# The last expert's rows are stored from ScalarE's queue instead of GpSimd's

## The chip, the cores and the metric

The kernel runs on one core of a Trainium2 chip. The metric is the device time of one execution in microseconds; before the change it is 2595.93 us, the median of three runs.

## The reference

The reference runs two transformer blocks over 256 tokens of width 1024, all in float32. The first block has two layers: attention with three branches beside a convolution, then a dense feed-forward layer (layer 0) or a mixture of experts (layer 1). The second block works on the result and on 256 context tokens: adaptive modulation, two attention mixers, and feed-forward layers. What matters here is the mixture of experts at the end of the first block, cut to its core:

```python
def moe_swiglu(h, router, wg, wu, wd):
    logits = (xt @ router).astype(jnp.float32)
    top_logit, top_e = lax.top_k(logits, TOP_K)      # TOP_K = 2 of 8 experts
    gate = jax.nn.softmax(top_logit, axis=-1)
    ...
    ys = lax.map(expert_block, (xs, blk_e)).reshape(n_slots, d)
    ys = ys * slot_gate[:, None].astype(ys.dtype)
    out = jax.ops.segment_sum(ys, slot_tok, num_segments=n_tok + 1)[:n_tok]
    return out.reshape(b, s, d)
```

Each token's row is the sum of the outputs of its two experts, weighted by its gates, and `x + moe` is the input of the second block.

## The kernel before

The kernel is written engine by engine: the program of each engine (SyncE, called SP in the profile; GpSimd, POOL; TensorE, PE; ScalarE, ACT; VectorE, DVE) stands in its own function, in the order in which it runs, and engines wait for each other on semaphores that are counted. Weights stream from HBM through a ring of six slots of 1 MB, and in the experts through four more buffers; SP issues nearly all of these loads, in one order, each when the slot's last use is signalled.

The eight experts are run one after the other, sorted by how many tokens they have: five heavy ones (up to 96 tokens) in a loop, then three light ones (up to 64). For each, TensorE makes gate and up products, ScalarE and VectorE the activation, and TensorE the down product, which for a light expert ends in one bank of `pacc`: 64 rows of 1024 numbers, laid out as two halves of 512 columns on partitions 0 to 63 and 64 to 127. At the end of a light expert (`light`, L2413 to L2415) ScalarE waits for TensorE (`y_done`) and for the buffer (`y_free`), and copies the bank to `ysum`, which the profile calls `chunks`. GpSimd (L957 to L974) waits for the copy (`y_copied`), stores the two halves to `expert_rows` in HBM with two transfers (L968), waits until they have landed (`y_written`) and frees the buffer. At the last expert it issues, between store and wait, `load_gates`: a load of one row of gates, broadcast to all partitions, into `gateb` (L945).

After the last expert GpSimd gathers each token's two rows from `expert_rows` with four indirect transfers of 128 rows (L979), two for each half of the tokens. VectorE adds them to the tokens (`add_rows`, L3307 to L3315); it then needs the context tokens (loaded by SP, L840, into `xc`) and `gateb` for the context's sum (`context_gated`, L3853 and L3858), scales the context's rows and the tokens' rows for the next normalisation (L2564), and TensorE transposes those (L1095). Meanwhile TensorE runs `context_out` (L1691, L1700), the context's output product, in whose middle it waits for the scaled rows. ScalarE's next work behind the copy is `norm_stats`: a table load with one small operation (L2190), and then the squares of the tokens that VectorE has made (L2198).

SP's loads at this place are, in this order: the last expert's down weights, four tiles of `in_swa_w_o`, two tiles of `in_swa_w_qkv` (L853), the context (L840), four more tiles of `in_swa_w_qkv`. SP and ScalarE have hardware queues of their own (`q1` and `q10` in the profile), and GpSimd's transfers go through a software queue (`q0`).

Of the kernel before, what the change touches and what calls it, by code (L numbers as in the profile page):

```python
# [49 lines left out]
NE = 8  # L50
CAP = 96
LIGHT_CAP = 64
HEAVY = 5
STEP = 32
GROUPS_OF = (3,) * HEAVY + (2,) * (NE - HEAVY)
FIRST_GROUP = tuple(sum(GROUPS_OF[:p]) for p in range(NE + 1))
# [94 lines left out]
def rows(a, off, dims):  # L151

    return bass.AP(tensor=a.tensor, offset=a.offset + off, ap=dims)
# [87 lines left out]
def beside_phase(e, phase):  # L241

    return [step for m in sorted(BESIDE.get(e, {})) if min(m // 8, 4) == phase for step in beside(e, m)]
# [49 lines left out]
def build(nc, a, out):  # L293
    ctx = ExitStack()
    with ctx:
# [3 lines left out]
        def sem(name):  # L299
            return ctx.enter_context(nc.semaphore(name))  # L300
# [53 lines left out]
        heads_ready = sem("heads_ready")  # L354
        sums_taken = sem("sums_taken")
        banks_left = sem("banks_left")
        root_in = sem("root_in")
        picked = sem("picked")
        slots_written = sem("slots_written")
# [9 lines left out]
        y_copied = sem("y_copied")  # L369
        y_shifted = sem("y_shifted")  # L370
        y_ready = sem("y_ready")
        y_written = sem("y_written")
# [129 lines left out]
        expert_rows = nc.dram_tensor("expert_rows", [SLOT_ROWS, D], F32, kind="Internal").ap()  # L502
# [55 lines left out]
        ysum = chunks[:, :].rearrange("p (h n) -> p h n", h=2)  # L558
# [226 lines left out]
        def gates_in(transfers):  # L785

            return 16 * transfers
# [40 lines left out]
        def _(sp):  # L828
# [35 lines left out]
            def expert_tile(n, e):  # L864

                tile = moe_plan[n]
                i = moe_place(n)
                _, kind, half, c, _ = tile
                if kind == "c":
                    src = col_tile(W["swa_w_qkv_2"][0], 256 * c)[0]  # L870
                elif kind == "d":
                    src = moe_down[bass.ds(e * FF1 + 2 * P * c, 2 * P), :].rearrange("(p k) n -> p k n", k=2)
                else:
                    f0 = HALVES[half][0]
                    src = (moe_gate if kind == "g" else moe_up)[bass.ds(e * D + P * c, P), f0:f0 + moe_width(tile)]
                sp.wait_ge(slot_free[i], moe_use[n] + 1)
                sp.dma_start(moe_view(tile), src).then_inc(tile_loaded[i], 16)
# [38 lines left out]
        def _(pool):  # L916
# [26 lines left out]
            def load_gates(dst, i, j, s):  # L943

                pool.dma_start(dst.rearrange("p (k n) -> p k n", k=8), rows(mod_rows_out, (2 * (48 * i + 8 * j) + s) * P, [[0, P], [2 * P, 8], [1, P]]))\  # L945
                    .then_inc(rpb_and_gates_moved, 16)

            written = 0
            for e in range(NE):
                if e == HEAVY + 1:  # L950
                    pool.wait_ge(gates_ready, 2)
                    pool.dma_start(mod_rows_out.rearrange("l c s n -> (c s) l n"),
                                   mod_rows_in.rearrange("r (l n) -> r l n", l=2)).then_inc(rpb_and_gates_moved, 16)
                    pool.wait_ge(rpb_and_gates_moved, gates_in(MODS_OUT))
                    load_gates(wv[:, 1, :], 0, 5, 1)
                o = STEP * FIRST_GROUP[e]
                pool.wait_ge(y_copied, e + 1)  # L957
                if e < HEAVY:
                    pool.dma_start(expert_rows[o:o + CAP, 0:512], ysum[0:CAP, 0, :]).then_inc(y_written, 16)
                    pool.dma_start(expert_rows[o:o + 32, 512:1024], ysum[96:128, 0, :]).then_inc(y_written, 16)  # L960
                    pool.wait_ge(y_ready, e + 1)
                    for g in (1, 2):
                        pool.dma_start(expert_rows[o + 32 * g:o + 32 * g + 32, 512:1024],
                                       ysum[64 * (g - 1):64 * (g - 1) + 32, 1, :]).then_inc(y_written, 16)
                    written += 64
                else:
                    for h in range(2):
                        pool.dma_start(expert_rows[o:o + LIGHT_CAP, 512 * h:512 * h + 512],  # L968
                                       ysum[LIGHT_CAP * h:LIGHT_CAP * h + LIGHT_CAP, 0, :]).then_inc(y_written, 16)
                    written += 32  # L970
                if e == NE - 1:
                    load_gates(gateb[:, :], 0, 2, 1)
                pool.wait_ge(y_written, written)
                pool.sem_inc(y_free, 1)  # L974
            pool.wait_ge(rows_wanted, 2)
# [1206 lines left out]
        def _(act):  # L2182
# [161 lines left out]
            def experts():  # L2344
# [20 lines left out]
                def context_step(step):  # L2365

                    if step == "raw":
                        norm_stats(raw_tokens, aside=probT[:, :])
                    elif step[0] == "c" and step[2] == "b" and int(step[1]) < FIRST_VALUE[0]:
                        head_squares()  # L2370
                    elif step[0] == "s":
                        i = int(step[1])
                        if i < 8:
                            act.wait_ge(shifted, due("shifted"))
                            for j in range(4):
                                act.activation(context_prob[:, j * S:j * S + S], context_prob[:, j * S:j * S + S], ACT.Exp,
                                               scale=-1.0, bias=den[:, 8 + (i % 4) * 4 + j:9 + (i % 4) * 4 + j],
                                               accum_out=den[:, 24 + (i % 4) * 4 + j:25 + (i % 4) * 4 + j])\
                                    .then_inc(exp_done, 1)
                            v = den[:, 40 + (i % 4) * 4:44 + (i % 4) * 4]  # L2380
                            act.activation(v, v, ACT.Exp).then_inc(exp_done, 1)
                        if i:
                            act.wait_ge(output_done, due("output_done"))
                            act.activation(context_shares, pada[:, S:2 * S], ACT.Copy).then_inc(shares_copied, 1)
                    elif step[0] == "t":
                        act.wait_ge(odd_filled, due("odd_filled"))
                        act.activation(context_probT[:, 512:1024], pt[1][:, :], ACT.Copy).then_inc(odd_copied, 1)
                        act.wait_ge(odd_copied, due("odd_copied"))
                        act.sem_inc(turn_free[2], 1)
                        act.sem_inc(probT_odd, 1)  # L2390

                def light(e):
                    before = 2 * FIRST_GROUP[e]
                    gone = 0
                    for half in range(2):
                        for phase in (0,) if half == 0 else (1, 2):
                            for step in beside_phase(e, phase):
                                context_step(step)
                        for k in (2 * half, 2 * half + 1):
                            act.wait_ge(gate_filled, before + (k + 1))  # L2400
                            if k >= 2:
                                act.wait_ge(act_made, before + (k - 1))
                            w = HALVES[half][1]
                            act.activation(gated[:, k % 2, 0:w], gate_bank[k % 2][:, 0:w], ACT.Silu).then_inc(gate_taken, 1)
                        for j in range(HALVES[half][1] // P * 2):
                            gone += 1
                            act.wait_ge(wide_filled, e * 14 + gone)
                            act.activation(stage, stage, ACT.Silu).then_inc(wide_taken, 1)
                            act.wait_ge(wide_taken, e * 14 + gone)
                    for phase in (3, 4):  # L2410
                        for step in beside_phase(e, phase):
                            context_step(step)
                    act.wait_ge(y_done, HEAVY + e + 1)  # L2413
                    act.wait_ge(y_free, e + 1)
                    act.activation(ysum[:, 0, :], down_main, ACT.Copy).then_inc(y_copied, 1)  # L2415
# [2 lines left out]
                    expert(e, e * 6, 3, e * 2)  # L2418
                for e in range(HEAVY, NE):
                    light(e)  # L2420

            act.wait_ge(x_or_odd_bias, 16)
            act.wait_ge(vector_setup, CLEARED)
# [91 lines left out]
        def _(ve):  # L2515
# [376 lines left out]
            def ffn_sum(dst, gates=None, apart=None):  # L2892
                f = group0[0] - 1
                n0, _, _, _, groups = ffn_plan[f]
                part = DOWN_PARTS * f
                first, u2, u4, u3 = [probT[:, 512 * j:512 * j + 512] for j in range(4)]
# [1047 lines left out]
```

## Time and profile before

| | us |
|---|---|
| runs | 2590.73, 2595.93, 2596.52 |
| median | 2595.93 |
| profiled execution, its own time | 2590.9 |
| its span, first to last instruction | 2589.0 |
| TensorE busy | 2487.2 |
| VectorE busy | 1160.4 |
| ScalarE busy | 446.6 |
| GpSimd busy | 112.6 |

Outside the span of the profiled execution lie 1.9 us. Its own time is 5.0 us under the median of the three runs. A timeline gives each instruction's start from the beginning of the span, its length, and in brackets how long its engine had been idle and who released it. A DMA's row on its engine is the issue alone; when the data has landed is told by the view of the DMA issues. Engines are named PE, DVE, ACT, POOL and SP; a trailing q means the engine's queue or sequencer.

### The profile page before, as it was taken

The page shows a single profiled execution, that of the slowest core. Times are in us where ns is not written, and L with a number is a line of the kernel's source. Part 1 is how long each engine was busy: PE and PEld are TensorE (multiplying, and loading weights), DVE is VectorE, ACT ScalarE, POOL GpSimd, SP SyncE. Part 2 cuts the span into 40 slices and gives each one's busy share as a digit, 9 for nine tenths or more (in the row PEclk, how much of TensorE's full clock was granted, in tenths as well). Part 3 has the DMA queues.
Part 4 walks back from the last instruction along what each step waited for, and adds up shares of the span by engine and source line. Part 5 has one row for each costly group of instructions (what it writes and reads, how often), then busy time and mean ns, then how long its engine had stood idle before and what let it go on. Part 6 is the DMA issues. An engine that isn't in the chain of part 4 may idle for free.

```text
span 2589.0 us, 45188 instructions
## 1 busy us (share of the span) xinstructions
PE 2487.2 (96%) x19099; PEld 1617.8 (62%) x19099; DVE 1160.4 (45%) x2748; ACT 446.6 (17%) x1000; POOL 112.6 (4%) x143
## 2 busy tenths in 40 slices
PE   7899999999999999999999997999999999999998
PEld 6659984765444343443433335997459958876993
DVE  5746675664210110102102216567656665354676
ACT  2231000223111010111112221000331001032000
POOL 1000000000100000000000010110100000040001
PEclk9999999999999999999999999999999999999999
DMA  7656544877999999999999994865315553232542
GB/s 226 214 196 212 169 174 162 267 249 260 334 423 423 410 415 418 405 421 406 409 419 419 423 416 152 169 213 174 119 59 170 165 177 98 98 98 88 174 165 96
DMA packets 245051, 652.67 MB, mean 252 GB/s; under 512 B 19897, under 2 KB 159553, under 8 KB 214000
## 3 DMA queue, kind: packets, MB, share of 16 engines
q1 hardware_dynamic: 236832, 625.37, 64.3%
q0 software_dynamic: 7344, 22.97, 3.6%
q8 instruction: 153, 2.51, 0.4%
q10 hardware_dynamic: 672, 1.41, 0.1%
q14 instruction: 50, 0.41, 0.0%
HBM read 636.92 MB, written 12.78 MB: 251 GB/s over the span
## 4 chain that ended last, share of the span: by engine, by line
PE 83%; DMA 9%; DVE 6%; issue 1%; ACT 1%; SPq 1%; DVEq 0%; POOL 0%; ACTq 0%; POOLq 0%
PE pacc L1443 15%; PE pacc L1525 9%; PE pt L1123 8%; PE pt L1443 6%; PE pacc L1481 6%; PE pacc L1552 5%; PE pt L1525 5%; PE pt L1481 3%; DMA ring<-in_moe_w_gate 3%; PE po L1525 3%; PE pada L1568 2%; PE pacc L1380 2%; PE pt L1420 2%; PE pt L2099 2%; PE pacc L1190 2%; DMA biasb<-in_moe_w_down 2%
## 5 line engine op out<-in xcount | busy, mean ns | idle before, releaser
L1525 PE MATMUL pacc<-ring,bigc 128*32 128x384 f32 (+1 forms) x1624 | 164.3, 541 | 7.7 <-DMA ring<-in_moe_w_gate 4.7
L1443 PE MATMUL pacc<-probT,prob 128*128 128x128 f32 x1440 | 170.9, 275 | 0.7 <-issue 0.7
L1443 PEld LDWEIGHTS pacc<-probT,prob 128*128 128x128 f32 x1440 | 165.7, 192 | 0.9 <-issue 0.9
L1552 PE MATMUL pacc<-ring,bigc 128*32 128x512 f32 x1376 | 163.6, 593 | 1.6 <-DMA ring<-in_moe_w_down 1.2
L1123 PE MATMUL pt<-ring,hT 128*128 128x256 f32 x704 | 158.4, 384 | 1.9 <-DVEq L2538 1.4
L3164 DVE TENSOR_TENSOR gateb<-kT,pt 128x512 f32<-128x512 f32 (+1 forms) x20 | 12.4, 621 | 328.2 <-PE pt L1525 327.8
L1123 PEld LDWEIGHTS pt<-ring,hT 128*128 128x128 f32 x704 | 134.3, 193 | 24.3 <-issue 5.5
L1481 PE MATMUL pacc<-prob,chunks 128*128 128x512 f32 x282 | 135.7, 592 | 0.0
L2816 DVE TENSOR_TENSOR prob<-ring 128x512 f32<-128x512 f32 x86 | 59.5, 692 | 158.9 <-PE pacc L1443 106.0
L1525 PEld LDWEIGHTS pacc<-ring,bigc 128*32 128x32 f32 x1624 | 56.3, 110 | 104.5 <-issue 81.3
L1552 PEld LDWEIGHTS pacc<-ring,bigc 128*32 128x32 f32 x1376 | 49.7, 110 | 97.1 <-issue 87.1
L1481 PEld LDWEIGHTS pacc<-prob,chunks 128*128 128x128 f32 x282 | 53.6, 190 | 67.4 <-issue 67.4
L2276 ACT ACTIVATE prob<-prob,den 128x512 f32<-128x512 f32 (+2 forms) x128 | 73.9, 578 | 107.1 <-DVEq L2705 103.7
L1123 PE MATMUL pt<-ring,prob 128*128 128x256 f32 x384 | 84.2, 379 | 0.0
L1525 PE MATMUL pt<-ring,bigc 128*32 128x384 f32 (+1 forms) x800 | 83.6, 528 | 0.0
L1123 PEld LDWEIGHTS pt<-ring,prob 128*128 128x128 f32 x384 | 72.6, 190 | 9.7
L3181 DVE COPY work<-pada 32x512 f32<-32x512 f32 x10 | 6.9, 689 | 157.9 <-PE pada L1568 157.7
L3451 DVE SCALAR_TENSOR_TENSOR bigc<-big,convw,bigc 128x256 f32<-128x256 f32 x180 | 73.8, 479 | 3.9 <-DVE prob L3504 0.5
L1525 PE MATMUL pacc<-prob,bigc 128*32 128x512 f32 (+1 forms) x720 | 73.1, 541 | 1.9 <-DMA prob<-in_moe_w_gate 1.7
L1525 PE MATMUL po<-ring,bigc 128*32 128x384 f32 (+1 forms) x632 | 74.8, 536 | 0.0
L1443 PE MATMUL pt<-probT,prob 128*128 128x128 f32 x624 | 73.9, 275 | 0.0
L1443 PEld LDWEIGHTS pt<-probT,prob 128*128 128x128 f32 x624 | 71.8, 192 | 0.0
(549 smaller groups left out, 4187.3 us busy)
## 6 DMA issues: line engine op xcount, KB each, us to landing
ring<-in_moe_w_down SPq DMA_DIRECT2D x86, 1024.0 KB, 12.6
ring<-in_w_gate_up SPq DMA_DIRECT2D x66, 1024.0 KB, 5.1
ring<-in_w_ada SPq DMA_DIRECT2D x48, 1024.0 KB, 5.5
ring<-in_moe_w_up SPq DMA_DIRECT2D x34, 1024.0 KB, 17.0
ring<-in_moe_w_up SPq DMA_DIRECT2D x45, 768.0 KB, 10.9
ring<-in_w_down SPq DMA_DIRECT2D x33, 1024.0 KB, 4.8
ring<-in_moe_w_gate SPq DMA_DIRECT2D x32, 1024.0 KB, 17.4
ring<-in_moe_w_gate SPq DMA_DIRECT2D x35, 768.0 KB, 16.1
```

Of the source, the lines that this page charges most:

```text
L1123: ins = pe.matmul(t[:, q * 256:q * 256 + n], src[:, k, q * P:q * P + P], w[:, k, 0:n], start=(k == 0), stop=(k == KC - 1))
L1190: ins = pe.matmul(pacc[:, o:o + b.nk], qTv[base:base + HD, qc, b.qt * P:b.qt * P + P], attention_view(b, j), start=True, stop=True)
L1380: ins = pe.matmul(pacc[:, o:o + 512], src[:, kc, q * P:q * P + P], w[:, k, h * 512:h * 512 + 512], start=(kc == 0), stop=(kc == KC - 1))
L1420: ins = pe.matmul(pt[cc][:, j * S + lo:j * S + lo + P], tiles[j][:, k, cc * P:cc * P + P], half(k, q), start=(k == 0), stop=(k == KC - 1))
L1443: ins = pe.matmul(bank_[:, o:o + P], left(k), right(k), start=(k == 0), stop=(k == 3))
L1481: ins = pe.matmul(down_bank[m][:, 0:512], left[m], right[m], start=(g == 0), stop=(g == groups - 1), skip_group_check=True)
L1525: ins = pe.matmul(into[32 * j:32 * j + 32, 0:w].rearrange("p (t n) -> p t n", n=2 * 32), rows_of[:, kc, 32 * g:32 * g + 32], strip_columns ...
L1552: ins = pe.matmul(down_main[32 * j:32 * j + 32, :], made[:, 2 * t + k, 32 * g:32 * g + 32], w[:, k, 512 * h:512 * h + 512], start=(t == k ...
L1568: ins = pe.matmul(down_rest[32 * j:32 * j + 32, :], actT[:, 2 * t + k, 32 * g:32 * g + 32], w[:, k, 512:1024], start=(t == 0), stop=last, ...
L2276: act.activation(prob[:, o:o + b.nk], prob[:, o:o + b.nk], ACT.Exp, scale=-1.0, bias=den[:, 8 + (i % 4) * 4 + j:9 + (i % 4) * 4 + j], accu ...
L2816: go(ve.tensor_tensor(s1, a21, a22, ALU.add))
L3451: go(ve.scalar_tensor_tensor(out=y[:, cc, :], in0=src, scalar=wk, in1=y[:, cc, :], op0=ALU.mult, op1=ALU.add))
```

## The change

The two stores of the last expert's rows move from GpSimd's program to ScalarE's. ScalarE waits until its own copy is done and issues them on its queue, with a new semaphore, `last_written`. GpSimd, which at this expert only loads the gates now, waits on that semaphore before it frees the buffer and gathers. The stores of the other seven experts stay.

```diff
+        last_written = sem("last_written")
...
                 else:
-                    for h in range(2):
-                        pool.dma_start(expert_rows[o:o + LIGHT_CAP, 512 * h:512 * h + 512],
-                                       ysum[LIGHT_CAP * h:LIGHT_CAP * h + LIGHT_CAP, 0, :]).then_inc(y_written, 16)
-                    written += 32
+                    if e < NE - 1:
+                        for h in range(2):
+                            pool.dma_start(expert_rows[o:o + LIGHT_CAP, 512 * h:512 * h + 512],
+                                           ysum[LIGHT_CAP * h:LIGHT_CAP * h + LIGHT_CAP, 0, :]).then_inc(y_written, 16)
+                        written += 32
                 if e == NE - 1:
                     load_gates(gateb[:, :], 0, 2, 1)
+                    pool.wait_ge(last_written, 32)
                 pool.wait_ge(y_written, written)
                 pool.sem_inc(y_free, 1)
...
                 for e in range(HEAVY, NE):
                     light(e)
+                act.wait_ge(y_copied, NE)
+                o = STEP * FIRST_GROUP[NE - 1]
+                for h in range(2):
+                    act.dma_start(expert_rows[o:o + LIGHT_CAP, 512 * h:512 * h + 512],
+                                  ysum[LIGHT_CAP * h:LIGHT_CAP * h + LIGHT_CAP, 0, :]).then_inc(last_written, 16)
```

On GpSimd the place is the end of the last expert. Its rows before are the two stores of the last light expert, the gates' load, and the first of the gathers with the work on the bias table behind them; in brackets stand the semaphores that a row waits for:

```order
L968 DMA expert_rows<-chunks 64x512 [waits y_written,y_copied]
L968 DMA expert_rows<-chunks 64x512
L945 DMA gateb<-mod_rows_out 128x8x128
L979 DMA kT<-expert_rows,top_i 128x1024 [waits y_written,rows_wanted]
L979 DMA kT<-expert_rows,top_i 128x1024 x3
L983 MEMSET biasb 16x889 [waits slot_free7,rpb_and_gates_moved]
```

and now:

```order
L970 DMA expert_rows<-chunks 64x512 [waits y_copied]
L970 DMA expert_rows<-chunks 64x512
L946 DMA gateb<-mod_rows_out 128x8x128 [waits y_written,y_copied]
L982 DMA kT<-expert_rows,top_i 128x1024 [waits last_written,y_written,rows_wanted]
L982 DMA kT<-expert_rows,top_i 128x1024 x3
L986 MEMSET biasb 16x889 [waits slot_free7,rpb_and_gates_moved]
```

The two stores are gone, the gates' load has taken over the wait for the copy, and the first gather waits on `last_written` as well.

On ScalarE the place is the copy of the last expert's rows. Before (`chunks<-pacc` is the copy; the rows behind it are `norm_stats`):

```order
L2387 ACTIVATE work<-pt 128x512 [waits odd_filled]
L2384 ACTIVATE qT<-pada 128x256 [waits odd_copied,output_done]
L2415 ACTIVATE chunks<-pacc 128x512 [waits y_free,y_done]
L2190 ACT_TABLE_LOAD
L2190 ACTIVATE scrap<-scrap 128x1
L2198 ACTIVATE prob,den<-x 128x1024 [waits x_ready]
```

and now:

```order
L2390 ACTIVATE work<-pt 128x512 [waits odd_filled]
L2387 ACTIVATE qT<-pada 128x256 [waits odd_copied,output_done]
L2418 ACTIVATE chunks<-pacc 128x512 [waits y_free,y_done]
L2427 DMA expert_rows<-chunks 64x512 [waits y_copied]
L2427 DMA expert_rows<-chunks 64x512
L2193 ACT_TABLE_LOAD
L2193 ACTIVATE scrap<-scrap 128x1
L2201 ACTIVATE prob,den<-x 128x1024 [waits x_ready]
```

The two stores stand right behind the copy and ahead of the table load.

## Rows read from the trace of the kernel before

**Rows 1.** page, busy time of an engine, share of the span, instructions

```profile
PE 2487.2 (96%) x19099; PEld 1617.8 (62%) x19099; DVE 1160.4 (45%) x2748; ACT 446.6 (17%) x1000; POOL 112.6 (4%) x143
```

**Rows 2.** timeline of PE; start, length, engine, operation, count, idle before and releaser

```profile
1567.66 1.97 PE L1095 MATMUL pacc<-const,qT 128*128 128x128 f32 x8 [7.85 <-DVE qT L2564]
...
1577.48 1.04 PE L1095 MATMUL pacc<-const,qT 128*128 128x128 f32 x8
```

**Rows 3.** two windows: busy by engine, then PEclk, the granted clock of TensorE

```profile
1559.80:1567.66 7.86, 0.01 (x2) 0.01 (x1) 7.03 (x9) 2.02 (x7) 3.26 (x1) 0.83 0.77 256
1567.66:1572.33 4.67, 4.67 (x13) 2.95 (x13) 3.85 (x12) 0.00 (x0) 0.00 (x0) 0.56 0.00 0
```

**Rows 4.** chain of waits, 1520 to 1600: start, length, what

```profile
1539.13 0.28 issue
...
1539.94 5.72 DMA expert_rows<-chunks
1545.70 0.79 issue
...
1550.37 9.89 DMA kT<-expert_rows,top_i
```

**Rows 5.** timeline of DVE behind the gathers

```profile
1556.14 2.61 DVE L3313 SCALAR_TENSOR_TENSOR x<-kT,logit,x 128x1024 f32<-128x1024 f32 x2 [20.29 <-DMA kT<-expert_rows,top_i]
1560.28 3.15 DVE L3313 SCALAR_TENSOR_TENSOR x<-kT,logit,x 128x1024 f32<-128x1024 f32 x2 [1.53 <-DMA kT<-expert_rows,top_i]
...
1564.20 1.22 DVE L3853 TENSOR_TENSOR kT<-pacc,gateb 128x1024 f32<-128x1024 f32 x1
```

**Rows 6.** DMA queues in 1539:1540 (first row) and 1543:1544: packets, MB, share

```profile
q1 hardware_dynamic: 105, 0.40, 99.8%
...
q0 software_dynamic: 48, 0.14, 35.9%
```

**Rows 7.** timeline of POOL behind the last expert's copy

```profile
1539.42 1.05 POOL L968 DMA_DIRECT2D expert_rows<-chunks  x2 [104.73 <-ACT chunks L2415]
1540.46 0.93 POOL L945 DMA_DIRECT2D gateb<-mod_rows_out  x1
1546.49 1.03 POOL L979 DMA_INDIRECT kT<-expert_rows,top_i  x1 [5.10 <-DMA expert_rows<-chunks]
```

**Rows 8.** timeline of SP's queue, 1540 to 1546

```profile
1533.78 11.29 SPq L853 DMA_DIRECT2D ring<-in_swa_w_qkv  x1
1545.12 3.48 SPq L840 DMA_DIRECT2D xc<-in_ctx  x1
```

**Rows 9.** DMA issues, 1500 to 1570: count, KB each, us from issue to landing

```profile
xc<-in_ctx SPq DMA_DIRECT2D x1, 1024.0 KB, 16.7
gateb<-mod_rows_out POOLq DMA_DIRECT2D x1, 512.0 KB, 8.2
```

**Rows 10.** timelines of SP's and ACT's queues at the kernel's start

```profile
0.76 0.45 SPq L853 DMA_DIRECT2D ring<-in_w_in  x1
...
0.76 0.50 ACTq L2184 DMA_DIRECT2D x<-in_x  x1
```

**Rows 11.** timeline of ACT around the copy of the last expert's rows

```profile
1538.53 0.60 ACT L2415 ACTIVATE chunks<-pacc 128x512 f32<-128x512 f32 x1 [3.21 <-PE pacc L1552]
1539.14 1.28 ACT L2190 ACT_TABLE_LOAD   x1
...
1558.84 1.06 ACT L2198 ACTIVATE prob<-x 128x1024 f32<-128x1024 f32 x1 [18.20 <-DVEq L3315]
```

**Rows 12.** DMA issues of the whole kernel

```profile
biasb<-skew_scratch POOLq DMA_DIRECT2D x48, 64.0 KB, 2.4
...
biasb<-skew_scratch SPq DMA_DIRECT2D x16, 64.0 KB, 2.6
...
out<-x ACTq DMA_DIRECT2D x1, 256.0 KB, 2.0
...
slot_rows<-qT,top_i POOLq DMA_INDIRECT x4, 4.8
```

## Prediction

> **What bounds the kernel now.** I read the page's busy times first: TensorE is busy for 96% of the span [rows 1], so time is saved only where TensorE waits, or where the chain that it waits for gets shorter. Next I read TensorE's timeline around the place of the change. Behind the last expert there is one idle stretch of 7.85 us, until 1567.66, and what ends it is VectorE's scaling of the token rows [rows 2]. So in this place the chain over the expert's rows, not TensorE, sets the end. The same two rows show what the idle stretch costs besides: eight transposes behind it take 1.97 us, the same eight ten microseconds later 1.04. The windows agree: the granted clock is 0.83 in the mean over the idle stretch and 0.56 over the 4.67 us behind it [rows 3], so most of that work runs at 1.2 GHz and not at 2.4.
>
> Third, the chain of waits through this stretch [rows 4]. ScalarE's copy ends at 1539.13. GpSimd takes 0.28 us to start; the landing of its second store takes 5.72 us from 1539.94 on, so it lands at 1545.66; 0.79 us later the first gather is issued; and from the last gather's issue at 1550.37 the landing takes 9.89 us, to 1560.26. VectorE then adds the rows of the first half (from 1556.14) and of the second (from 1560.28), and takes up the context's sum at 1564.20 [rows 5]. A microsecond taken off between 1539.13 and 1546.49 is therefore worth up to one at the end, as TensorE's idle stretch is 7.85 us long and everything behind it hangs on TensorE and VectorE.
>
> Last, the DMA views. The engines are full here: between 1539 and 1540 only SP's queue moves data, at 99.8% of the 16 engines, although GpSimd has issued its store; its queue's first packets are seen between 1543 and 1544 [rows 6]. GpSimd's stores start at 1539.42 [rows 7], so their data waits more than 3 us. SP itself stands in an issue: its second load of the query weights is issued at 1533.78 and the issue alone takes 11.29 us, to 1545.07, then the context's takes 3.48 [rows 8].
>
> **The change, part by part.**
>
> *Removed from GpSimd:* two issues, 1.05 us together [rows 7]. They stood ahead of the load of the gates, which moves up by that and is not on the chain: it landed 8.2 us after its issue at 1540.46, at 1548.7, and is first read at 1564.20 [rows 5, 7, 9]. Cost nothing; it has 15 us of cover. It moves ahead of nothing that the chain needs, as the gathers stand behind it on GpSimd's queue before and after.
>
> *Added to ScalarE:* a wait on its own copy and two issues. I charge the wait with the 0.28 us that GpSimd needed [rows 4] (0 would be the other end), and each issue with 0.50, what an issue on ScalarE's queue took at the kernel's start [rows 10]. Stores start at 1539.42 and 1539.92. Behind them on ScalarE stand a table load, one small operation, and then nothing until 1558.84, 18.2 us of idle time [rows 11]; a microsecond there is covered. If the cover went, the squares at 1558.84 would be late; that takes an issue that lasts more than 16 us.
>
> *Changed: the queue of the store.* No row of this kernel shows a store of ScalarE's beside a full SP queue, so its landing is bounded from both sides: 2.0 us, what the output store of twice the size took on ScalarE's queue with the engines nearly empty [rows 12], and 5.72, what the same bytes took at this moment on GpSimd's queue [rows 4]. In between lies the whole gain: the second store lands at 1539.92 plus that, against 1545.66, so the gain is 3.7 us at one end and 0.0 at the other. I take 5.2 us. It is much nearer to the second row, because that row has the same bytes, destination and moment, and because over 3 of its 5.72 us passed before a byte moved [rows 6], while SP's queue had the engines: a wait that a newcomer on any queue has. That hardware queues are not quicker as such is seen in the bias loads: 2.4 us from GpSimd, 2.6 from SP [rows 12]. I take off the half microsecond for GpSimd's work on the descriptors (1.05 us for two, [rows 7]). The sum is 1539.92 + 5.2 = 1545.1, a gain of 0.5 us.
>
> The Trainium skill ("DMA: Bandwidth & Descriptors", section "Latency and other measured facts") puts the first byte at about 0.6 us on a hardware queue and 1 us on the software one; an estimate by that page alone would be a gain of 0.4 us. This trace has over 3 us to the first packet instead.
>
> *Changed: GpSimd's wait.* One more wait, on the new semaphore, ahead of the old one, which has then long been satisfied. Behind it on GpSimd stand the four gathers and the bias work, as before; the 0.79 us from landing to gather stays.
>
> *What is late next.* If the gathers came much earlier, VectorE would wait for the context, which lands 16.7 us after its issue at 1545.12, at 1561.8 [rows 8, 9]. It is needed at 1564.20, so 2.4 us is the most that passes through.
>
> *Sum.* 0.5 us off the profiled execution: 2590.9 - 0.5 = 2590.4. The median of the three runs before is 2595.93, 5.0 above that execution; against the median I forecast 2595.4.
>
> **The rivals.**
>
> *A. ScalarE's issue stands behind SP's.* Both queues are hardware queues, and at 1539.42 SP is in the middle of an issue that ends at 1545.07 [rows 8]. If the part that makes descriptors serves one at a time, the first store is issued at 1545.07 and the second at once or behind the context's issue of 3.48 us: 1545.6 or 1549.1. With 5.2 us to landing and 0.79 to the gather, the gathers start at 1551.6 or 1555.1, 5.1 to 8.6 us late. In full that would be the loss. But the engines would have cleared SP's backlog meanwhile, and indirect transfers landed in 4.8 us elsewhere [rows 12] and not 9.89, which gives back up to 5.1. So the loss lies between 0 and 8.6; I take 4, and the time is 2599.9. It decides from the point at which ScalarE's issue row is longer than about 1 us. For it: 11.29 us of issue are a queue that is full, and the move goes from a queue that doesn't share SP's generator to one that may. Against it: at 0.76 SP and ScalarE issued at the same time, in 0.45 and 0.50 us [rows 10]; the two overlap wholly, though neither met a full queue there. The Trainium skill speaks for this rival ("Perfetto Trace Analysis", section on the HWDGE DMA instruction): the generator is shared by its two sequencers and locked for one until all its descriptors are made, and that wait is inside the reported issue. By that rule the time is this rival's.
>
> *B. The store is as quick as on empty engines.* Landing after 2.0 us gives 3.7, of which 2.4 pass before the context is late; a shorter idle stretch may give back the 0.9 us of slow transposes [rows 2]. That is 3.3 us: 2592.6. Against it: rows 6, a full set of engines.
>
> *C. The store was not what the gathers waited for.* Then nothing moves: 2595.9. The chain names the store as the last releaser, and GpSimd idles 5.10 us for it [rows 7]; little speaks for this.
>
> **How the numbers follow.** Forecast 0.50, A 0.33, B 0.12, C 0.05. About 0.3% of 2596 us, 7.8 us, is what a measurement of this kernel can tell from no change (the three runs alone spread over 5.8). Forecast, B and C lie inside; of A only its far end lies outside, so slower gets 0.06, and faster 0.03 for a gain beyond every cap above. The range goes from B with some of the spread of the runs, 2589.5, to A with 6 us of loss, 2602.0.
>
> **What would show it.** Right: ScalarE's two store rows start by 1539.5 and take some 0.4 to 0.5 us each, GpSimd's first gather starts 0.5 us nearer to the copy's end, and the idle stretch of TensorE shrinks by as much. Step by step: the copy's end to the first issue at most 0.28 us; the second store's issue to landing near 5.2. A is right if a store row lasts microseconds and ends with SP's long issue, and the gather starts more than 5 us later behind the copy. B is right if landing takes 2 us and VectorE waits for the context at the sum of 1564.20. My prediction is wrong if the total moves by more than 7.8 us, or if the stretch from the copy's end to the first gather, 7.36 us now, changes by more than 2 either way.

## The result, and the profile after

| | before | after |
|---|---|---|
| median of 22 runs each, us | 2592.1 | 2596.42 |
| range of the runs, us | 2588.11 to 2599.57 | 2591.33 to 2602.11 |
| span of the profiled execution, us | 2589.0 | 2594.5 |
| copy's end to landing of the second store, us | 6.53 | 9.15 |
| copy's end to first gather, us | 7.36 | 10.01 |
| copy's end to TensorE's restart, us | 28.53 | 30.63 |

The changed kernel takes 1.0015 times as long, with a 95% interval of 1.0008 to 1.0021: 3.9 us more, between 2.1 and 5.4. That is less than 0.3%, and the forecast time of 2595.4 us is near, but the sign is wrong: 0.5 us was to be gained. That the time is near is luck: the forecast started from 2595.93 us, the median of three runs, and the median of 22 runs before is 2592.1.

First, that the change does what it says. The page's part on DMA queues, packets and MB in front, has for GpSimd's queue (q0) and ScalarE's (q10):

```profile
q0 software_dynamic: 7248, 22.71, 3.5%
q10 hardware_dynamic: 832, 1.67, 0.2%
```

On the page of before these were 7344 packets and 672. The same 0.26 MB is 96 packets on GpSimd's queue and 160 on ScalarE's.

TensorE's timeline after, the rows that answer to [rows 2], and the window of the idle stretch, which answers to the first of [rows 3] (PEclk is the third number from the end):

```profile
1573.22 1.97 PE L1098 MATMUL pacc<-const,qT 128*128 128x128 f32 x8 [9.94 <-DVE qT L2572]
...
1583.07 1.04 PE L1098 MATMUL pacc<-const,qT 128*128 128x128 f32 x8
```

```profile
1563.28:1573.22 9.94, 0.00 (x1) 0.00 (x0) 9.04 (x11) 2.98 (x7) 3.33 (x1) 0.70 0.61 199
```

The idle stretch grew from 7.85 to 9.94 us. The granted clock sank lower on the average of the stretch (0.70, before 0.83), but the transposes behind it cost the same 1.97 us as before, so the clock adds nothing here.

The chain of waits after, from the copy on, answers to [rows 4]:

```profile
1541.99 0.61 ACT chunks L2418
1542.60 0.02 issue
1542.62 0.51 ACTq L2427
1543.13 0.04 issue
1543.17 8.57 DMA expert_rows<-chunks
...
1551.81 0.79 issue
1552.60 1.03 POOL kT L982
...
1556.46 9.36 DMA kT<-expert_rows,top_i
```

Read against [rows 4] it gives the account. Start of the first store behind the copy's end: 0.03 us, before 0.28. Landing of the second store: 8.57 us from the start of its issue, before 5.72. Landing to gather: 0.79, unchanged. Landing of the last gather: 9.36, before 9.89. The store lands 2.62 us later behind the copy, the gathers give back about 0.5, and TensorE restarts 2.10 us later.

The copy itself ended at 1542.59 in this execution and at 1539.13 in that of before. Those 3.46 us arose upstream of everything that the change touches, and they are a scatter of executions: in the five kernels below in which the store stays on GpSimd's queue the copy ends between 1540.83 and 1545.95. So 3.46 + 2.10 = 5.56 us account for the 5.5 us between the two spans, and only the 2.10 belong to the change. They are the low end of the measured interval; up to 3.3 us above them, if they are real, have no place in these two traces. From here on I compare stretches that start at the copy's end.

ScalarE and SP after, the rows that answer to [rows 11] and [rows 8]:

```profile
1541.99 0.60 ACT L2418 ACTIVATE chunks<-pacc 128x512 f32<-128x512 f32 x1 [3.21 <-PE pacc L1555]
1542.62 1.22 ACTq L2427 DMA_DIRECT2D expert_rows<-chunks  x2
1543.86 1.28 ACT L2193 ACT_TABLE_LOAD   x1 [1.28 <-issue]
```

```profile
1537.23 11.33 SPq L854 DMA_DIRECT2D ring<-in_swa_w_qkv  x1
1548.62 3.44 SPq L841 DMA_DIRECT2D xc<-in_ctx  x1
```

ScalarE's two issues take 1.22 us together, the first 0.51 by the chain, from 1542.62 to 1543.84, while SP stands in an issue from 1537.23 to 1548.56. What is late is the landing. The DMA queues in two windows of 1 us, 1546 to 1547 and 1548 to 1549 (packets, MB, share of the 16 engines), answer to [rows 6]:

```profile
q1 hardware_dynamic: 150, 0.30, 79.6%
q10 hardware_dynamic: 47, 0.09, 25.2%
```

```profile
q0 software_dynamic: 49, 0.20, 54.0%
q1 hardware_dynamic: 45, 0.09, 25.3%
q10 hardware_dynamic: 45, 0.08, 22.2%
```

ScalarE's first packets come in the window that begins at 1546, 3.4 to 4.4 us after the issue; GpSimd's before came 3.6 to 4.6 us after theirs [rows 6, 7]. In these two traces a newcomer waits about as long on either queue. In the second window a third queue has joined: q0, which at this moment carries only the gates' load. Packets are served nearly one for one, 49, 45 and 45, and the packets of the gates' load are the largest, so it takes 54% of the engines. GpSimd's row says when it was issued, and the view of the issues when things landed:

```profile
1542.88 0.93 POOL L946 DMA_DIRECT2D gateb<-mod_rows_out  x1 [104.72 <-ACT chunks L2418]
```

```profile
gateb<-mod_rows_out POOLq DMA_DIRECT2D x1, 512.0 KB, 9.3
expert_rows<-chunks ACTq DMA_DIRECT2D x2, 128.0 KB, 7.5
```

The 7.5 is the median of the two stores: the first lands 6.5 us after its issue, the second 8.6 (before 5.3 and 5.7). The gathers wait for the second.

Before, the gates' load stood behind the stores in one queue [rows 7]. Now it is issued 0.29 us behind the copy's end and runs beside them.

### The profile page after: what moved, and what is told of

Read it like the earlier page. It is cut to its first block, busy times and chain, and to the rows that moved or that the text cites. A ratio compares the mean times of both kernels' runs of the same rounds, so it can differ in the third digit from the quotient of the medians.

```text
span 2594.5 us, 45188 instructions
## 1 busy us (share of the span) xinstructions
PE 2488.5 (96%) x19099; PEld 1620.1 (62%) x19099; DVE 1160.5 (45%) x2748; ACT 446.5 (17%) x1000; POOL 110.9 (4%) x141
## 4 chain that ended last, share of the span: by engine, by line
PE 82%; DMA 9%; DVE 6%; issue 1%; SPq 1%; ACT 1%; DVEq 0%; ACTq 0%; POOL 0%; POOLq 0%
PE pacc L1446 15%; PE pacc L1528 9%; PE pt L1126 8%; PE pt L1446 6%; PE pacc L1484 6%; PE pacc L1555 5%; PE pt L1528 5%; PE pt L1484 3%; DMA ring<-in_moe_w_gate 3%; PE po L1528 3%; PE pada L1571 2%; PE pacc L1383 2%; PE pt L1423 2%; PE pacc L1193 2%; DMA biasb<-in_moe_w_down 2%; PE po L1484 1%
```

## The experiments

The question was why the landing takes 3 us more. The theories: the *neighbour* (the gates' load now competes), the *generator* (SP's issues delay the making of ScalarE's descriptors, the single orders that the DMA engines work off; a mild form of rival A), the *packets* (160 take more turns than 96), and the *queue itself*. The table has what each kernel of the study gave. Each stretch starts at the copy's end of its own trace, in us; the time ratio is that against the kernel before, where it was timed.

| kernel | landing | first gather | TensorE restarts | time ratio, 95% |
|---|---|---|---|---|
| before | 6.53 | 7.36 | 28.53 | 1 |
| after | 9.15 | 10.01 | 30.63 | 1.0015 (1.0008 to 1.0021) |
| e8, after once more | 9.34 | 10.19 | 30.74 | |
| e1, after, gates early | 8.13 | 8.95 | 29.12 | 1.0009 (1.0000 to 1.0018) |
| e6, after, gates late | 8.16 | 9.96 | 31.34 | |
| e2, before, gates early | 7.44 | 8.27 | 29.39 | 1.0001 (0.9992 to 1.0010) |
| e4, after, SP held | 8.69 | 9.54 | 31.80 | |
| e5, e1 with twice the packets | 8.68 | 9.50 | 29.39 | |
| e9, e1, more behind the store | 8.06 | 8.87 | 29.86 | |
| e11, e1, gates again behind it | | 8.92 | 29.65 | |
| e10, e2, more behind the store | 7.50 | 8.34 | 28.96 | |
| e12, e2, gates again behind it | | 7.70 | 28.10 | |
| e3, before, SP held | 6.47 | 7.30 | 25.21 | 0.9986 (0.9975 to 0.9997) |
| e7, e3, gates early, more held | 7.36 | 8.19 | 26.06 | 0.9995 (0.9986 to 1.0004) |

In e11 and e12 the chain runs over the added transfer, so that the landing isn't in it; the gather starts some 0.8 us behind the landing everywhere but in e6, where the gates' issue stands between (1.80). Kernels without a time ratio were run once, for their trace.

**e1: the changed kernel with the gates' load some 33 us earlier.** GpSimd issues it at the last expert as soon as VectorE has taken that expert's turned products.

```diff
+                if e == NE - 1:
+                    pool.wait_ge(turned_taken, 2 * FIRST_GROUP[NE])
+                    load_gates(gateb[:, :], 0, 2, 1)
                 pool.wait_ge(y_copied, e + 1)
...
                 if e == NE - 1:
-                    load_gates(gateb[:, :], 0, 2, 1)
                     pool.wait_ge(last_written, 32)
...
```

> The changed kernel, with the load of the gates issued by GpSimd as soon as VectorE's last turn of the last expert is done (about 30 us before the copy) and no longer beside the store. Theory 1 (the gates' load, which stood behind the stores in one queue, now competes with them from a third queue, packet by packet): ScalarE's second store lands in 5 to 6 us instead of 8.57, the stretch from the copy's end to the first gather is at most 7.5 us (10.01 with the change, 7.36 before), and the time is that of the kernel before or up to 1 us less. Theory 2 (ScalarE's queue is slower by itself beside SP's long issue, whoever else is there): landing stays at 8 us or more, the stretch at about 10, and the time stays 2 to 4 us above the kernel before.

The chain of waits of e1, then its DMA queues from 1548 to 1549, and ScalarE's alone from 1548.6 to 1551:

```profile
1541.79 0.61 ACT chunks L2420
1542.42 0.51 ACTq L2429
...
1542.96 7.56 DMA expert_rows<-chunks
...
1551.34 1.03 POOL kT L984
```

```profile
q1 hardware_dynamic: 261, 0.36, 99.9%
q10 hardware_dynamic: 16, 0.02, 6.4%
...
q10 hardware_dynamic: 4, 0.01, 1.2%
```

The landing falls from 8.57 to 7.56 us: about 1 us of the loss is the neighbour, and the first store gains nearly as much (5.7 us from its issue, in the changed kernel 6.5). In the window in which 45 of the store's packets still ran after the change, 16 are left. But 7.56 is far from the 5.72 of before: the neighbour isn't all. By the time of the whole kernel e1 is not told from the changed kernel, as their intervals overlap.

**e2: the same edit to the kernel before.** It is the control: the store stays on GpSimd's queue, and the gates' load is gone from behind it.

> The kernel before, with the gates' load moved in the same way; the stores stay on GpSimd. Theory 1 and theory 2 both: the stores stood ahead of the gates in their queue, so their landing stays at 5.7 us and the stretch from the copy's end to the first gather at 7.4 or 0 to 0.5 less; the time is within 1 us of the kernel before. If the stretch falls by more than 1 us, the gates had cost something before as well, and the comparison in e1 has to be made with this kernel.

```profile
1540.23 0.61 ACT chunks L2416
...
1541.12 0.52 POOL expert_rows L971
1541.64 6.63 DMA expert_rows<-chunks
...
1549.10 1.02 POOL kT L980
```

This I had not thought of: without the gates' load *behind* it, the store lands 0.9 us *later* (6.63 for 5.72). With that load out of the way in both, the two queues differ by 8.13 - 7.44 = 0.69 us at the landing and 0.68 at the gather. So the queue alone costs 0.7 us at these points, although ScalarE starts 0.25 us sooner. It isn't seen further on: e1's TensorE restarts 0.27 us before e2's.

Both differences lie in the tail of the second store. The first store lands 5.6 us behind the copy's end before, 5.6 in e2 and 5.7 in e1; the second at 6.53, 7.44 and 8.13. Of e1's 160 packets 156 begin within 6.2 us of the copy's end, the last four in the window from 1548.6; of e2's 96 all but one, a packet of a few bytes, begin within 5.8 us. The store is as late as its last packet.

**e3: the kernel before, SP's later loads held.** SP issues the context only when the store has landed, and the query weights when the gathered rows are back.

```diff
+                if n == pre_moe + 4:
+                    sp.wait_ge(y_written, 416)
+                    sp.wait_ge(slot_free[6], 1 + moe_uses[6])
+                    sp.dma_start(xcv, W["ctx_2"][0]...).then_inc(context_or_even_bias, 16)
+                    sp.wait_ge(rows_back[1], 32)
...
```

> The kernel before; SP loads the context only when the last expert's rows have landed, and the two tiles of query weights only when the gathered rows are back. It asks what SP's backlog costs in this place. Both theories say nothing of the store (the tiles of in_swa_w_o still fill the engines when it is issued), so 7.4 us to the first gather, or 0 to 1 less. If the gathers are slow because they share the engines with SP, the last gather lands 5 to 7 us after its issue instead of 9.9, TensorE's restart comes 24 to 26 us behind the copy's end instead of 28.5, and the time falls by 2 to 5 us. If they are slow by themselves, nothing changes, or the held weights come late and cost some us.

The chain of waits of e3, then TensorE's restart:

```profile
1545.12 5.66 DMA expert_rows<-chunks
...
1552.95 6.41 DMA kT<-expert_rows,top_i
```

```profile
1569.52 1.27 PE L1097 MATMUL pacc<-const,qT 128*128 128x128 f32 x8 [4.50 <-DVE qT L2566]
```

The store's landing hardly moves (5.66, before 5.72), so SP's backlog of issues isn't what the store waits for. But the four gathers land 6.3 to 6.5 us after their issues instead of 7.0 to 9.9, and TensorE's idle stretch is 4.50 us instead of 7.85. (The row of 6.41 is that of the second gather, of four, from which the chain now runs on through VectorE's additions.) It is the fastest kernel of the study: 2589.57 us, 3.6 us under before (0.8 to 6.5).

**e4: the changed kernel with SP's loads held until the store has landed.** SP waits for `last_written` ahead of the fifth load of the stretch.

```diff
+                if n == pre_moe + 4:
+                    sp.wait_ge(last_written, 32)
```

> The changed kernel; SP's two tiles of query weights and the context wait until the store has landed, so that SP issues nothing while ScalarE issues and while the store's descriptors are made. The gates' load stays beside the store. Theory 1: the gates still compete, landing stays at 7 to 8.5 us. Theory 2: with SP's 11 us issue out of the way landing falls to 5.7 us or less, and the stretch from the copy's end to the first gather to 7.4 or less.

The chain of waits of e4, then SP's queue:

```profile
1545.12 8.12 DMA expert_rows<-chunks
...
1557.97 10.98 DMA kT<-expert_rows,top_i
```

```profile
1523.59 5.90 SPq L856 DMA_DIRECT2D ring<-in_swa_w_o  x4
1553.26 0.99 SPq L856 DMA_DIRECT2D ring<-in_swa_w_qkv  x2
```

SP issues nothing from 1529.49 to 1553.26, all through the store, and the store still takes 8.12 us. That is 0.45 us less than after and 0.65 less than e8, of a loss of 2.85: SP's issues and loads have at most a small part of the whole. They may have most of the 0.7 us that is ScalarE's queue alone, as holding them brought only 0.06 us on GpSimd's queue (e3 against before). They do set the wait for the first packet: it comes in the window from 1546 to 1547, 1.4 to 2.4 us after the issue, and the first store lands 5.3 us after its issue, in the changed kernel 6.5. The second has a tail once more: between 1551.5 and 1553 the 16 engines are busy for less than a quarter, and some of its packets are still to come:

```profile
q1 hardware_dynamic: 23, 0.08, 13.1%
q0 software_dynamic: 17, 0.05, 9.2%
q10 hardware_dynamic: 5, 0.01, 1.5%
```

So what the last packets wait for isn't the mean load of the engines; what it is, the trace doesn't show. What was held is loaded beside the gathers, the last of which lands in 10.98 us, and TensorE restarts later than in any other kernel of the study.

**e5: e1 with twice the packets.** Each of the two stores is cut into two of 256 columns; the wait is for four.

```diff
-                    act.dma_start(expert_rows[o:o + LIGHT_CAP, 512 * h:512 * h + 512],
...
+                    for c in range(2):
+                        act.dma_start(expert_rows[o:o + LIGHT_CAP, 512 * h + 256 * c:512 * h + 256 * c + 256],
```

> The kernel of e1 (stores on ScalarE's queue, gates early), with each of the two stores cut into two of 256 columns: the same bytes in rows of 1 KB, so 320 packets instead of 160 on ScalarE's queue (in e1 the landing was 7.56 us; GpSimd's queue sends the same stores in 96 packets). Theory 3 (the engines take the queues in turn packet by packet, and ScalarE's queue cuts the store into more and smaller packets than GpSimd's, so that it needs more turns beside SP): the last store lands 9 to 11 us after the second issue's place, the stretch from the copy's end to the first gather is 10.5 to 13 us instead of 8.95. Theory of bytes (a queue gets its share of the bytes, whatever their packets): the stretch grows by the two added issues alone, about 1 us, to 9.5 to 10.

The page's row on ScalarE's queue, and the chain of waits:

```profile
q10 hardware_dynamic: 992, 1.67, 0.2%
```

```profile
1543.11 0.61 ACT chunks L2420
...
1543.74 0.51 ACTq L2430
...
1545.65 6.74 DMA expert_rows<-chunks
```

160 packets more cost 8.68 - 8.13 = 0.55 us, and the first gather comes 9.50 us behind the copy, far from the 10.5 to 13 that the theory of packets had. The last issue starts 1.37 us later behind the copy than in e1, but in both kernels ScalarE's first packets come only 3.8 us behind the copy, when all issues are over; so the 0.55 us may well be the packets' own. At that price the 64 packets between 96 and 160 would cost some 0.2 us, an estimate (0.55 x 64 / 160, with packets of half the size). So the packet count alone doesn't make the 0.7 us, but a part of it isn't excluded.

**e6: the changed kernel with the gates' load behind the wait for the store,** so that it can't compete, and stands ahead of the gathers.

```diff
-                    load_gates(gateb[:, :], 0, 2, 1)
                     pool.wait_ge(last_written, 32)
+                    load_gates(gateb[:, :], 0, 2, 1)
```

> The changed kernel, with the load of the gates issued after the wait for the store and not before it, so directly ahead of the gathers. Theory 1 with theory 3 (the gates take about 1 us of the landing, the packets the rest): the store lands as in e1, 7 to 8 us behind the second issue, not 8.57, and the wait for the store ends 8 to 8.5 us behind the copy's end; the first gather comes 0.9 us later than that, for the gates' issue. If the gates were all of it, landing is 5.7; if they are nothing, 8.5.

```profile
1541.86 7.58 DMA expert_rows<-chunks
...
1550.02 0.92 POOL gateb L946
...
1555.11 10.10 DMA kT<-expert_rows,top_i
```

The landing is 7.58 us, as in e1 (7.56), by another way of keeping the gates out: the neighbour's 1 us stands on two experiments. The gain goes at once into the gates' issue ahead of the gathers and their landing of 10.10.

**e7: e3 with the gates early and two tiles of `in_swa_w_o` held until the last copy.** The hope was a version better than e3.

```diff
+                if n == pre_moe + 2:
+                    sp.wait_ge(y_copied, NE)
                 if n == pre_moe + 4:
...
```

> The kernel of e3 (stores on GpSimd; SP holds the context until they have landed and the query weights until the rows are back), with the gates' load early as in e2, and the last two tiles of in_swa_w_o held until the last copy. A try for the best kernel. If a store's wait for its first packet is SP's backlog in the engines, the store lands 3 to 5 us behind its issue instead of 5.7, TensorE restarts 22 to 24 us behind the copy's end (25.2 in e3) and the time is 4 to 7 us below the kernel before. If the held tiles come late, TensorE waits inside context_out and the gain of e3 shrinks.

No gain: the landing is 6.55 us, as in e2, and the ratio 0.9995. TensorE restarts 26.06 us behind the copy, later than e3's 25.21 and not at the expected 22 to 24. The landing behind the copy is 0.9 us later than e3's (7.36, 6.47), as e2's was than that of before; e7 differs from e3 by the held tiles as well.

**e8: the changed kernel once more,** unedited, to see how far the stretch repeats.

> The changed kernel once more, unedited, to see how far the landing and the stretches vary from one execution to the next: theories 1 and 3 expect 8 to 9 us of landing and 9.5 to 10.5 us from the copy's end to the first gather, as in the first look at it (8.57 and 10.01).

The landing is 8.77 us, the gather 10.19 us behind the copy: differences of two tenths mean nothing. Those of 0.7 to 1 us above are well over that, and each is seen in more than one kernel.

**e9 and e10: more work behind the store.** If a store lands sooner because something stands behind it in its queue, an idle transfer of 128 rows of 4 KB behind it must do the same. In e9, whose line is shown, it stands on ScalarE's queue (e1 otherwise), in e10 on GpSimd's (e2 otherwise).

```diff
+                act.dma_start(spare_rows, W["ctx_2"][0][0:P, :]).then_inc(spare_moved, 16)
```

> The changed kernel with the gates' load issued at the last turn (as in e1), and behind the two stores on ScalarE's queue one more transfer of 128 rows of 4 KB from HBM to HBM that nothing on the way to the gathers needs. Theory W (a store's last packets and its signal come sooner when other work stands behind it in its queue): the landing of the last store falls from e1's 7.56 us to about 6.6, copy end to landing from 8.13 to about 7.2. Theory G (that is a trait of GpSimd's queue alone, or of the gates' load): landing stays at 7.4 to 7.8 us, copy end to landing at 8.0 to 8.4. If the store shares its queue's turns with the transfer behind it, the landing gets later, to 8.5 us or more.

> The kernel before with the gates' load issued at the last turn (as in e2), and behind the two stores on GpSimd's queue the same idle transfer of 128 rows of 4 KB. Theory W: copy end to landing goes back from e2's 7.44 us to the 6.5 of the kernel before, landing from 6.63 to about 5.7. If it was something of the gates' load itself (its small packets), or chance: copy end to landing stays at 7.3 to 7.5. The gathers stand behind the idle transfer on the same queue in either case and their landing gets later.

The store's row in the chain of e9, then of e10:

```profile
1542.48 7.47 DMA expert_rows<-chunks
```

```profile
1542.50 6.69 DMA expert_rows<-chunks
```

Neither moved (7.56 and 6.63 without it). A plain transfer behind the store doesn't bring it forward.

**e11 and e12: the same with a second reading of the gates' row,** into 128 spaced rows of HBM, as the transfer behind the store.

```diff
-                act.dma_start(spare_rows, W["ctx_2"][0][0:P, :]).then_inc(spare_moved, 16)
+                act.dma_start(spare_rows[:, 0:D].rearrange("p (k n) -> p k n", k=8),
+                                rows(mod_rows_out, 2 * 2 * 8 * P + P, [[0, P], [2 * P, 8], [1, P]])).then_inc(spare_moved, 16)
```

> As in e9, but the transfer behind the two stores on ScalarE's queue is a second reading of the same row of gates into 128 spaced rows of HBM: 128 small rows from one hot place, as the gates' load itself, instead of 16 KB runs. Theory S (small packets behind a store in its queue bring its landing forward by 0.9 us): landing falls from 7.5 to about 6.6 us, copy end to landing from 8.1 to about 7.2. Theory N (what stands behind the store does nothing for it, and the 0.9 us are something of the moment at which the gates' load is issued): landing 7.4 to 7.8, copy end to landing 8.0 to 8.4.

> As in e10, but with that second reading of the row of gates behind the two stores on GpSimd's queue. Theory S: copy end to landing is 6.4 to 6.7 us, as in the kernel before, landing 5.6 to 5.9. Theory N: copy end to landing stays at 7.3 to 7.6 us, landing at 6.5 to 6.8.

GpSimd's first gather in e11 (copy's end 1542.82) and in e12 (1545.95):

```profile
1551.74 1.03 POOL L986 DMA_INDIRECT kT<-expert_rows,top_i  x1 [40.90 <-DMA expert_rows<-chunks]
```

```profile
1553.65 1.03 POOL L985 DMA_INDIRECT kT<-expert_rows,top_i  x1 [5.43 <-DMA expert_rows<-chunks]
```

On ScalarE's queue nothing moves (8.92 us, e1 8.95); but there the added transfer is 1040 packets, and on GpSimd's queue 144, so the two are not quite the same. On GpSimd's the gather comes 7.70 us behind the copy, between e2's 8.27 and the 7.36 of before. Neither expectation was met there: some 0.6 of the 0.9 us came back, in this one kernel. What the gates' load does for a store ahead of it stays open; that it does so on GpSimd's queue is shown by three kernels without it (e2, e7 and e10, landing 7.36 to 7.50 us behind the copy) against two with it (before and e3, 6.53 and 6.47); why it does is not.

## Why the prediction was wrong

**The step that failed** is the landing of ScalarE's second store: "I take 5.2 us". It took 8.57 and, in e8, 8.77, which is above the upper bound of 5.72 as well. Its reason, that over 3 us pass before a byte moves, held on ScalarE's queue too: 3.4 us at least passed. What failed is the bound. The row of 5.72 [rows 4] was taken as the price of a store of these bytes at this moment. It was the price of that store with the gates' load behind it in the same queue; without it the same store costs 6.63 on the same queue (e2).

**The gates' load was costed at nothing** ("Cost nothing; it has 15 us of cover"), and that is the same error seen from the other side. As a load it is free, as forecast: it landed 9.3 us after its issue, before the context's sum needed it. As a neighbour it is not. The stretch from the copy's end to the first gather grew by 2.65 us, above the 2 that the prediction had set as its own sign of being wrong. Step by step it is:

- 10.01 - 8.95 = 1.1 us: the load runs beside the store on another queue (after against e1; e6 agrees at the landing).
- 8.95 - 8.27 = 0.7 us: ScalarE's queue against GpSimd's with the load away (e1 against e2).
- 8.27 - 7.36 = 0.9 us: the favour that the load did the store when it stood behind it is lost (e2 against before).

Each step is shown by one edit (the second with the queue as the only difference between e1 and e2): with the gates' load out of the way in both, 0.7 of the 2.65 us are left, so 2.0 us hang on where that load stands. What the first step consists of is seen in the window with three queues. The third is a number without a mechanism. So is the second: SP's loads may be most of it and the packet count a part (e4, e5), and no kernel here has the store on ScalarE's queue with both the gates' load away and SP held. The split is one of the gather's start and not of the kernel's time, whose intervals are wider than these steps.

**The smaller terms.** The first store started 0.03 us behind the copy (forecast at most 0.28); the issues took 1.22 us together (forecast 0.50 each); ScalarE's cover held, with 20.07 us of idle time ahead of the squares; the 0.79 us to the gather stayed. The half microsecond taken off for GpSimd's work on the descriptors has no counterpart: ScalarE's issues are no shorter than GpSimd's [rows 7]. Of the loss, 0.5 us came back in the gathers' landing, a term the sum did not have.

**Rival A** came nearest with its change, 4 us of loss against 3.9, but that is luck, as its mechanism isn't what the rows show. Its own test was an issue row of ScalarE's longer than about 1 us that ends with SP's: the two rows last 1.22 us together and end 4.7 us before SP's does. With SP silent (e4) the store is slow all the same. By the Trainium skill's rule on a generator that is locked for one sequencer ("Perfetto Trace Analysis", section on the HWDGE DMA instruction) the wait would have stood inside ScalarE's issue rows, had SP's issue held the lock for its 11.33 us; it doesn't, so here that issue was no such lock. **Rival B** (landing after 2.0 us) and **rival C** (the store isn't what the gathers waited for) are refuted by the chain: 8.57 us, and the store still what released the first gather.

The estimate by the Trainium skill's first-byte figures ("DMA: Bandwidth & Descriptors", section "Latency and other measured facts"), 0.4 us gained, isn't borne out: with the engines full, both queues' first packets came more than 3 us after the issue.

## What to carry to other kernels

A duration from a trace is the price of a transfer with its neighbours: before it is carried to another queue, look at what stood behind it in the old queue and what will run beside it in the new one. A small load that was queued behind an urgent store can become its competitor when the store leaves the queue; here that was 1 us. Where urgent transfers meet full engines, as the gathers did here, try holding back what isn't needed yet (e3, 3.6 us) before trying another queue.

## What the hardware showed unexpectedly

- Without the gates' load, the second store was slower on ScalarE's hardware queue than on GpSimd's software queue: 7.47 to 7.58 us from the second issue to landing (e1, e6, e9) against 6.55 to 6.69 (e2, e7, e10). The first store landed 5.7 us behind the copy's end in e1 and 5.6 in e2.
- An issue of SP's that lasts 11.33 us doesn't hold up ScalarE's: two issues in 1.22 us inside it.
- SP's backlog hurt the gathers and hardly the store: holding it (e3) took the gathers' landings from 7.0 to 9.9 us to 6.3 to 6.5, and the second store's from 5.72 to 5.66.
- The landing was that of the last few packets: in e4 five packets of the store began between 1551.5 and 1553, when the engines were busy for less than a quarter.
- A load behind a store in GpSimd's queue went with a landing 0.9 us sooner; a plain transfer of the same size there did not (e10), and a second reading of the gates' row brought some 0.6 us at the gather (e12).
